# The left factor written into ZU's operand, and the convolution's low part in four pieces

### Which function is being tuned?

```python
def wkv_scan(r, w, k, v, z, b, s0, reverse):
    xs = tuple(jnp.moveaxis(t, 1, 0) for t in (r, w, k, v, z, b))

    def step(s, inp):
        r_t, w_t, k_t, v_t, z_t, b_t = inp
        sz = jnp.einsum('bhvk,bhk->bhv', s, z_t)
        s = s * w_t[:, :, None, :] + sz[..., None] * b_t[:, :, None, :] + v_t[..., None] * k_t[:, :, None, :]
        return s, jnp.einsum('bhvk,bhk->bhv', s, r_t)

    s_final, o = lax.scan(step, s0, xs, reverse=reverse)
    return jnp.moveaxis(o, 0, 1), s_final

def conv_module(glu_a, glu_b, conv_w, conv_b, ln_g, ln_b):
    u = glu_a * jax.nn.sigmoid(glu_b)
    u = depthwise_conv(u, conv_w, conv_b).astype(jnp.float32)
    ...
    return jax.nn.silu(u).astype(glu_a.dtype)

# in trunk_layer:
    y_c, s_f, s_b = rwkv7_bidirectional(r, kc, vc, xw_f, xw_b, xa_f, xa_b, xg, lp, s0_f, s0_b)
    y = jnp.concatenate([y_a.astype(x.dtype), y_b, y_c.astype(x.dtype)], axis=-1) @ lp['w_out']
```

### What does the change do?

The left factor eE has no buffer of its own any more: it is the first half of ZA, whose layout becomes (half, head, column) in place of (head, half, column). GpSimd's copy goes, TensorE's wait for GpSimd's Bb moves from ZU to QMq, and ScalarE's wait before it writes eE is for ZU of two units earlier in place of Bb's. The other buffers of that list move up by one. The convolution's low part, one operation on four tiles in period 3, becomes four on one tile each, in periods 3 to 6, just ahead of Bb and after a wait for VectorE's kd.

```diff
--- before.py
+++ after.py
@@ -393,7 +393,7 @@
             Nm[z], o = carve(region, 2 * PIECE if z == 0 else 0, HH, CHUNK)
             XT[z], o = carve(region, o, 2, 2, P)
             TTm[z], o = carve(region, o, HH, CHUNK)
-            ZA[z], o = carve(region, o, HH, 2, HD)
+            ZA[z], o = carve(region, o, 2, HW)
             ZU[z], o = carve(region, o, HH, 2, HD)
             QT[z], o = carve(region, o, 2, CT, CHUNK)
             zrT[z], o = carve(region, o, CT, 2, P)
@@ -420,7 +420,8 @@
         eN, b1 = ([carve(*late.pop(0), HW)[0] for z in range(2)] for _ in range(2))
         sqb, _ = carve(*early_out.pop(0), HW)
         kkn = [carve(*at, HW)[0] for at in (early_out.pop(6), early_out.pop(5), k2)]
-        eE, eP, eT, kd, btil, ktil, tW, tA = ([carve(*early_out.pop(0), HW)[0] for z in range(2)] for _ in range(8))
+        eP, eT, kd, btil, ktil, tW, tA = ([carve(*early_out.pop(0), HW)[0] for z in range(2)] for _ in range(7))
+        eE = [ZA[z][:, 0, :] for z in range(2)]
         Kbar = b1
         assert P_OUT // 2 % RING == 0 and N_SPLIT % SPLITS == 0
 
@@ -839,19 +840,18 @@
                 elif step == "Bb":
                     pool.wait_ge(s_rtil, 2 * v + 2)
                     pool.wait_ge(s_rexp, 2 * v + 2)
-                    if v >= 2:
-                        pool.wait_ge(s_rZU, v - 1)
-                    nc.gpsimd.tensor_copy(ZA[z][:, :, 0, :], eE[z].rearrange("p (h c) -> p h c", h=HH))
                     if v >= 3:
                         pool.wait_ge(s_rQM, v - 2)
                     pool_tt(Am[v % 3][:, :, 0, :], btil[z].rearrange("p (h c) -> p h c", h=HH), eT[z].rearrange("p (h c) -> p h c", h=HH), ALU.mult)
                     pool_tt(Kbar[z], ktil[z], eT[z], ALU.mult).then_inc(s_rpl, 1)
 
             for u in PERIODS:
-                if u == 3:
-                    pool.wait_ge(s_cy, 1)
-                    pool_tt(yl[:, 6:6 + BT, :], cz, yh[:, 6:6 + BT, :].bitcast(F32), ALU.subtract).then_inc(s_cyh, 1)
                 for step in steps(ORDER_POOL, u):
+                    if step[0] == "Bb" and 3 <= u < 3 + BT:
+                        t = u - 3
+                        pool.wait_ge(s_cy, 1)
+                        pool.wait_ge(s_rkd, step[1] + 1)
+                        pool_tt(yl[:, 6 + t, :], cz[:, t, :], yh[:, 6 + t, :].bitcast(F32), ALU.subtract).then_inc(s_cyh, 1)
                     if step != ("kk", 0):
                         rwkv_step(u, *step)
 
@@ -1147,16 +1147,16 @@
                 elif step == "ZU":
 
                     pe.wait_ge(s_rTu, LEVELS * (v + 1))
-                    pe.wait_ge(s_rpl, v + 1)
                     pe.wait_ge(s_rAVc, v + 1)
                     for h in range(HH):
                         for c in range(2):
-                            last = mm(ps[half(c), 4 * z, toks(h)], TTm[z][half(c), h, :], ZA[z][half(c), h, :, :].rearrange("p a b -> p (a b)"),
+                            last = mm(ps[half(c), 4 * z, toks(h)], TTm[z][half(c), h, :], ZA[z][half(c), :, HD * h:HD * h + HD],
                                       start=True, stop=True)
                     last.then_inc(s_rZU, 1)
                 elif step == "QMq":
 
                     pe.wait_ge(s_rZUc, v + 1)
+                    pe.wait_ge(s_rpl, v + 1)
                     pe.wait_ge(s_rAm, v + 1)
                     for i in range(CT):
                         for c, hp in ((0, 0), (1, 1), (1, 0), (0, 1)):
@@ -1344,7 +1344,7 @@
                         if p == t == 0:
                             pe.wait_ge(s_rdone, NU - 1)
                         out_tile(0, p, t)
-            pe.wait_ge(s_cyh, 1)
+            pe.wait_ge(s_cyh, BT)
 
             for j in range(N_OUT):
                 for p in range(0 if j else 3, OUT_PARTS - (2 if j == N_OUT - 1 else 0)):
@@ -1628,7 +1628,7 @@
                 elif step == "eW":
                     ac.wait_ge(s_rsig, v + 1)
                     if v >= 2:
-                        ac.wait_ge(s_rpl, v - 1)
+                        ac.wait_ge(s_rZU, v - 1)
                     AC(eE[z], tW[z], ACT.Exp, scale=DECAY / 2, bias=expb[:, 8:9]).then_inc(s_reW, 1)
                 elif step == "exps":
                     if v >= 2:
@@ -1650,7 +1650,7 @@
                     AC(bkT[z].rearrange("p q i c -> p (q i c)"), ps[:, 3, :], ACT.Copy).then_inc(s_rtc, 1)
                 elif step == "AV":
                     ac.wait_ge(s_rAV, v + 1)
-                    AC(ZA[z][:, :, 1, :], ps[:, 6, HW:2 * HW].rearrange("p (h c) -> p h c", h=HH), ACT.Copy).then_inc(s_rAVc, 1)
+                    AC(ZA[z][:, 1, :], ps[:, 6, HW:2 * HW], ACT.Copy).then_inc(s_rAVc, 1)
                 elif step == "ZU":
                     ac.wait_ge(s_rZU, v + 1)
                     AC(ZU[z].rearrange("p h a c -> p (h a c)"), ps[:, 4 * z, :], ACT.Copy).then_inc(s_rZUc, 1)
```

### Where does the old version spend its time?

The page is one execution under the profiler, slowest core; times in us unless marked ns, Lnnn a source line. Parts: engine busy times, 40 slices in busy tenths (PEclk is TensorE's granted clock), DMA queues, the critical chain, the costliest instruction groups (busy, mean ns, idle before and its releaser), DMA issues.

```text
span 2125.8 us, 41275 instructions
## 1 busy us (share of the span) xinstructions
PE 2045.0 (96%) x17678; PEld 1801.6 (85%) x17678; DVE 1203.7 (57%) x2074; ACT 737.9 (35%) x1298; POOL 233.0 (11%) x381
## 2 busy tenths in 40 slices
PE   5999999998889999998999999999999999999997
PEld 3579999876667878787999999999999998887886
DVE  2337648874758887544555555546546544445544
ACT  3232222222554554223423323323332333333333
POOL 1001000001235544100000000000000000000001
PEclk9999999999989999999999999999999999999999
DMA  9998767655010100743544444444444436434341
GB/s 364 362 346 297 270 236 279 236 212 164 2 34 8 31 4 15 269 146 105 173 163 149 154 149 149 161 141 149 168 134 150 157 120 242 134 124 133 119 139 60
DMA packets 206055, 342.85 MB, mean 161 GB/s; under 512 B 15997, under 2 KB 139699, under 8 KB 203760
## 3 DMA queue, kind: packets, MB, share of 16 engines
q1 hardware_dynamic: 194560, 301.59, 41.4%
q0 software_dynamic: 11312, 38.61, 4.9%
HBM read 332.62 MB, written 10.31 MB: 161 GB/s over the span
## 4 chain that ended last, share of the span: by engine, by line
PE 89%; DVE 4%; DMA 2%; ACT 2%; issue 2%; POOL 1%; SPq 0%; DVEq 0%; ACTq 0%; POOLq 0%
PE ps L889 25%; PE ps L891 25%; PE ps L890 25%; PE ps L928 2%; DMA ring<-in_w_mod_dram 2%; PE ps L1136 1%; PE ps L1144 1%; PE ps L1127 1%; PE ps L1261 1%; PE ps L1154 1%; PE ps L1225 0%; PE ps L1053 0%; PE ps L1067 0%; PE ps L1362 0%; PE ps L1228 0%
## 5 line engine op out<-in xcount | busy, mean ns | idle before, releaser
L1826 DVE TENSOR_TENSOR w_split<-ring,w_split 128x1024 fp32r<-128x1024 f32 (+1 forms) x392 | 476.7, 1219 | 538.3 <-ACT w_split L1478 536.8
L1478 ACT ACTIVATE w_split<-ring 128x1024 fp32r<-128x1024 f32 (+1 forms) x392 | 411.3, 1052 | 841.2 <-PE ps L891 764.1
L889 PE MATMUL ps<-h_split,w_split 128*128 128x384 f32 x1776 | 595.9, 336 | 0.4 <-DVE h_split L2281 0.4
L891 PE MATMUL ps<-h_split,w_split 128*128 128x384 f32 x1776 | 593.4, 334 | 0.0
L890 PE MATMUL ps<-h_split,w_split 128*128 128x384 f32 x1776 | 593.4, 334 | 0.0
L889 PEld LDWEIGHTS ps<-h_split,w_split 128*128 128x128 f32 x1776 | 333.3, 188 | 8.0 <-issue 8.0
L890 PEld LDWEIGHTS ps<-h_split,w_split 128*128 128x128 f32 x1776 | 333.4, 188 | 0.0
L891 PEld LDWEIGHTS ps<-h_split,w_split 128*128 128x128 f32 x1776 | 333.3, 188 | 0.0
L889 PE MATMUL ps<-w_split,h_split 128*128 128x512 f32 (+1 forms) x528 | 200.1, 379 | 0.1
L890 PE MATMUL ps<-w_split,h_split 128*128 128x512 f32 (+1 forms) x528 | 196.0, 371 | 0.0
L891 PE MATMUL ps<-w_split,h_split 128*128 128x512 f32 (+1 forms) x528 | 195.8, 371 | 0.0
(11 more groups left out here) (404 smaller groups left out, 2569.8 us busy)
## 6 DMA issues: line engine op xcount, KB each, us to landing
ring<-in_w_up_dram SPq DMA_DIRECT2D x88, 1024.0 KB, 4.9
ring<-in_w_in_dram SPq DMA_DIRECT2D x46, 1024.0 KB, 7.4
ring<-in_w_down_dram SPq DMA_DIRECT2D x44, 1024.0 KB, 5.5
ring<-in_w_mod_dram SPq DMA_DIRECT2D x64, 512.0 KB, 7.6
ring<-in_w_mod_dram SPq DMA_DIRECT2D x32, 1024.0 KB, 5.8
arena<-in_w_mod_dram POOLq DMA_DIRECT2D x32, 512.0 KB, 5.5
ring<-in_w_out_dram SPq DMA_DIRECT2D x16, 1024.0 KB, 5.5
consts<-in_w_mod_dram POOLq DMA_DIRECT2D x64, 256.0 KB, 4.5
```

The costliest lines, as they stand in the source:

```text
L889: mm(o_, lh, rh, start=start, stop=False)
L891: return mm(o_, ll, rh, start=False, stop=stop)
L1478: AC(wh[k % SPLITS][:, 0:width(n)], arrived(n), ACT.Copy).then_inc(s_hi, 1)
L1826: V.tensor_tensor(wl[k % SPLITS][:, 0:w], arrived(n), wh[k % SPLITS][:, 0:w].bitcast(F32), ALU.subtract).then_inc(s_lo, 1)
```

### How long did it take before?

| | |
|---|---|
| time, median of three runs | 2126.3 us |
| span of the profiled execution | 2125.8 us |
| TensorE busy | 2045.0 us (96%) |
| VectorE busy | 1203.7 us (57%) |
| ScalarE busy | 737.9 us (35%) |
| GpSimd busy | 233.0 us (11%), 381 instructions |
| chain that ended last | PE 89%, DVE 4%, DMA 2%, ACT 2%, issue 2%, POOL 1% |
| recurrence, by the copies L844 | one at 590.26 us, one at 770.56 us |

### What was predicted before the run?

The recurrence was taken as bound by a chain through TensorE, VectorE and ScalarE, what follows by TensorE. Terms -1.2 + 0.6 - 0.4 = -1.0 us took 2126.3 to 2125.3 us, range 2122.8 to 2127.6.

### Did it help?

The edit hardly moved the run time (+0.23%).

The changed kernel takes 2131.45 us (median of 13 runs), the one before 2125.88 us (13 runs): ratio 1.0023, 95% interval 1.0015 to 1.003, so slower by 0.23%, about 5 us.

What follows compares the result with a forecast made beforehand.

Steps and rivals of the forecast that it cites:

- its balance for VectorE: In the recurrence: less disturbance of VectorE, summed as -1.2 + 0.6 - 0.4 = -1.0 us.
- 0.4 us gained by removing the copies: In the recurrence: removed GpSimd copies no longer stretch VectorE in a few periods, 0.02 us on average, 0.4 us in all.
- The copy that goes is not on the chain: In the recurrence: removing seventeen GpSimd copies of 0.40 us, about 6.8 us, takes no time off the chain.
- Each piece stretches an operation by 0.1 to 0.2 us: Before Bb: four pieces of 0.86 us each may stretch a VectorE decay-factor operation, 0.4 to 0.8 us coming back.
- The one large operation costs 1.20 us: Beside the convolution's low part of 3.44 us: two VectorE operations on the chain lose 0.93 + 0.27 = 1.20 us once.
- The moved waits and the new layout are free: In the recurrence: TensorE's wait moves from ZU to QMq, none disappearing; ScalarE's new wait for an earlier ZU costs nothing.
- The way to the other side: Pieces and earlier GpSimd work beside VectorE's SBUF operations on the chain: 18 periods lose 0.3 us each, giving 2131 us.
- slower by over 0.2%: Outcome class for the whole kernel's time, given a chance of 0.04.

### Why was the prediction wrong?

**The measured outcome and its main cause.** The kernel became 0.23% slower, about 5 us, because GpSimd's two-operand operations now start just ahead of VectorE's operations with two operands in SBUF and hold them up until they are over. Taking the copy out and cutting the convolution's low part in four each made such meetings; together they made VectorE's operations in the recurrence 2.7 us longer in all. With a dummy copy put back in the copy's place and the four pieces moved to periods in which VectorE reads PSUM, everything else of the change being kept, the kernel took 1.0002 times the time of before (0.9992 to 1.0012) against 1.0023 (1.0015 to 1.003) for the change, and the recurrence, in one profiled execution of each, fell from 248.2 to 243.6 us (244.0 before). The step of the prediction that failed is its balance for VectorE: 0.6 us lost to the pieces and 0.4 us gained by removing the copies, where the rows show 2.5 us lost to the pieces and 2.5 us lost to the product in the copy's place, with 1.3 us gained in other rows.

**"The copy that goes is not on the chain": right, and it was the wrong question.** GpSimd does wait for VectorE ahead of it, and its 6.8 us bought nothing. But the copy set when the product behind it starts. VectorE multiplies the output O with parameters (O * par) in nine output steps, the finals. The copy held this product up by little, since it takes 0.40 us; the product that took its place needs 0.73 us, and O * par went from 0.53 to 0.88 us in seven of nine finals. With the left factor's part of the change alone the time was 0.10% above before (1.0001 to 1.0019). The prediction had counted 0.4 us in favour of removing the copies, for less disturbance. Some rows did become shorter, by 2.4 us in this kernel and by 1.3 us in the whole change, but O * par alone lost 2.5 us, and the net has the wrong sign. The profile of before had the evidence: the row of O * par at 0.53 us beside 0.42 us in a final without GpSimd's work, with the copy over it, and the sum behind it at 0.84 us with GpSimd's product over it. The timelines of both engines in one final show that VectorE pays for whatever starts there.

**"Each piece stretches an operation by 0.1 to 0.2 us": mis-sized.** Each piece met one operation of VectorE, and the four rows were 0.83, 0.25, 0.61 and 0.82 us longer than before (1.25 against 0.42, 0.68 against 0.43, 1.25 against 0.64, 1.23 against 0.41), 2.5 us in all where 0.4 to 0.8 us was forecast. In the third case the left factor's part of the change alone already made the row 0.98 us. An operation that meets another at its start doesn't share with it but waits for its end; so the price is the other's remaining length, up to the piece's whole 1.00 us. Three of the four were met at their start, which is no accident. Two pieces start when VectorE's kd is ready, and VectorE has one short merge (0.35 us) between kd and the operation that was met; the third follows the root on GpSimd for whose result VectorE waits. With the pieces alone the kernel was 0.12% slower; moved to periods in which VectorE has no operation with two operands in SBUF beside them, four pieces of the same 1.00 us cost nothing that could be measured (0.9999, 0.9989 to 1.0008). The piece was also taken as a quarter of 3.44 us, 0.86 us, and took 1.00 us.

**"The one large operation costs 1.20 us": the rows nearly right, the gain smaller.** Its two neighbours came back from 1.36 and 0.83 us to 0.43 and 0.42 us, so 1.34 us in the rows, and the period got 0.76 us shorter, seen in both kernels that have the pieces in quiet periods.

**The moved waits and the new layout are free**, as forecast: with the left factor's part of the change and a dummy copy, the recurrence took 243.9 us against 244.0 us before, and no kind of VectorE's rows changed by 0.1 us in all. In time alone this run isn't told apart from the one without the copy (1.0006, 0.9996 to 1.0015, against 1.0010).

**The way to the other side was named, with almost the right time, and given too small a chance.** The sentence on the strongest rival had both mechanisms and 2131 us, and "slower by over 0.2%" had 4 in 100. That its time fits is in part luck: it had each of 18 periods lose 0.3 us, while the change's periods came out between 0.4 us shorter and 1.0 us longer. Rows that were already stretched in the kernel before, and the fact that both new starting times are set by VectorE's own progress, were reason to give it much more.

The Trainium skill, page "SBUF — State Buffer", section "Who interferes with whom", says that an operation of VectorE with two inputs in SBUF contends with a GpSimd operation that reads SBUF. Section "SBUF: two separate sides" of the same page of the Trainium skill says that whichever of the two starts first keeps the shared ports for its whole instruction. The traces agree: VectorE's row ended 0.27 to 0.28 us after GpSimd's, whether that took 0.40, 0.73 or 1.00 us, and pieces beside operations that read PSUM stretched none.

**What stays open.** The meetings' size in the rows isn't their price. When GpSimd's work was made to wait until both operations of the finals were over, they were 6.2 us shorter in the rows, but the recurrence 2.5 us, partly since GpSimd's later work met other products (0.77 and 0.83 us for 0.62 and 0.42 us before). And one part of the loss has no cause yet. The recurrence has 18 periods of about 14.5 us, one for each unit. Period 7 took 14.52 us before, 15.09 us in the change and 15.10 us with the left factor's part alone; in the two kernels with GpSimd's copy back it took 14.53 and 14.56 us. Period 8, in which parameters of the next group are loaded, took 14.33 us before, 15.10 us in the change and between 13.99 and 14.89 us in the six experiments. In both TensorE is late without a wait that the profile shows, and in period 8 no row of VectorE is longer. Up to 1.3 of the change's 4.2 us may be this, and 1.1 of the 1.4 us with the left factor's part alone, so the share of the copy's removal by itself rests on a time only just clear of noise. It wasn't tried. Outside these two periods the recurrence took 215.2 us before, 218.0 us in the change and 214.5 us in the change without the meetings.

### What carries over to other kernels?

GpSimd work off the critical path is not free if it reads SBUF while VectorE, on the path, has operations with two operands in SBUF: look at what GpSimd's operation will start beside, not only at how long it takes or how idle GpSimd is. Before taking out or cutting a helper's operation, see what moves into its place and what releases both; put a piece where VectorE reads PSUM or reduces (in the kernel before, a reduction of 256 columns took 0.42 us while GpSimd made products, and 0.42 us elsewhere). In the rows such waiting shows as longer VectorE operations, not as idle time: compare durations of one line among themselves and lay the two engines' timelines side by side.

### What did the runs show of the hardware?

A VectorE product of 256 columns takes 0.42 us alone, and behind a GpSimd operation it ends 0.27 to 0.28 us after that one's end. GpSimd's subtraction takes 1.00 us for 384 columns and 3.44 us for 1536: four pieces cost 4.0 us of GpSimd for 3.44. A GpSimd copy of 0.40 us ahead of a product of 0.73 us kept VectorE's product at 0.53 us where without the copy it took 0.88 us. An operation of VectorE with a single operand tensor was held up too: one of four columns that takes 0.17 us alone took 0.66 us in the kernel before and ended at 688.34 us, 0.02 us after GpSimd's product (687.59 to 688.32 us).
